# Branch projections as three passes of split weights, merged branch by branch

## The diff under test

The branch weights move from the direct stream into the common split stream: each gate tile (8 blocks) is followed by its branch tile (4 blocks), so a layer has 288 blocks for its 24 merge tiles where it had 192, and the direct stream loses its `proj` units (24 of 36). A branch product becomes three passes per block, which needs a high and a low part of the branch inputs: ScalarE copies the high part of one branch into a buffer `br_hi` that the three branches share in turn, VectorE subtracts to get `br_lo` in place of `br`. For that the merge order becomes branch by branch: all 8 tiles of pooling, then Fourier, then attention. `br_hi` lies where the third staging slot was, so `stage` has two slots. How many units ScalarE and VectorE split ahead is now given by `ahead`.

```diff
-DENSE_STAGE = 3
+DENSE_STAGE = 2
...
-MERGE = [(j, b) for j in range(KD) for b in (1, 2)] + [(j, 0) for j in range(KD)]
+ORDER = (1, 2, 0)
+MERGE = [(j, b) for b in ORDER for j in range(KD)]
...
-        tiles += [(("gate", layer, m), KD) for m in range(KD * BRANCHES)]
+        for m in range(KD * BRANCHES):
+            tiles += [(("gate", layer, m), KD), (("proj", layer, m), KB)]
...
+    def ahead(self, *key):
+
+        last = self.first[key + ("end",)]
+        return last // SPLIT_BLOCKS + (3 if last % SPLIT_BLOCKS == SPLIT_BLOCKS - 1 else 2)
+
...
         for m in range(KD * BRANCHES):
             tile("gate", layer, m)
+            tile("proj", layer, m)
             if m % 4 == 2 and m < 2 * (HEADS - 1):
                 add(("d", direct_at[("head", layer, m // 4 + 1)]))
-            add(("d", direct_at[("proj", layer, m // 2)]))
...
     stage = dense.take("stage", [P, DENSE_STAGE, SPLIT_BLOCKS * P])
+    br_hi = dense.take("br_hi", [P, KB, T], F32R)
...
     br = mixer.take("br", [P, BRANCHES, KB, T])
+    br_lo = Region(br_at).take("br_lo", [P, BRANCHES, KB, T], F32R)
...
+            def branch_hi(b, k):
+
+                if b != ORDER[0]:
+                    act.wait_ge(S("walked"), walk.tile("proj", layer, KD * ORDER.index(b) - 1))
+                if b == 0:
+                    act.wait_ge(S("br_a"), earlier("br_a", layer) + 4 * (k + 1))
+                elif b == 1:
+                    act.wait_ge(S("br_b"), earlier("br_b", layer) + k + 1)
+                else:
+                    act.wait_ge(S("br_c"), earlier("br_c", layer) + GROUPS // 2 * len(streams(layer)))
+                act.activation(br_hi[:, k, lc:T], br[:, b, k, lc:T], ACT.Copy).then_inc(S("br_hi"), 1)
+
...
             pooled(2)
             pooled(3)
+            if layer == 1:
+                act.wait_ge(S("walked"), walk.tile("proj", 0, KD * BRANCHES - 1))
+            for k in range(KB):
+                branch_hi(1, k)
...
             def gate_tanh(m):
 
-                split_hi(walk.units_up_to("gate", layer, m) + 1)
+                split_hi(walk.ahead("proj", layer, m))
                 j, b = MERGE[m]
                 act.wait_ge(S("walked"), walk.tile("gate", layer, m))
                 if m >= 1:
...
+                    if n == second_branch(layer):
+                        for k in range(KB):
+                            branch_hi(2, k)
...
+            for k in range(KB):
+                branch_hi(0, k)
...
+            def branch_lo(b, k):
+
+                dve.wait_ge(S("br_hi"), branch_part(layer, b, k))
+                dve.tensor_tensor(br_lo[:, b, k, lc:T], br[:, b, k, lc:T], br_hi[:, k, lc:T], ALU.subtract).then_inc(S("br_lo"), 1)
+
...
-                dve.wait_ge(S("o_full"), earlier("o_full", layer) + m + 1)
+                dve.wait_ge(S("walked"), walk.tile("proj", layer, m))
...
             def after_merge(m):
-                split_lo(walk.units_up_to("gate", layer, m) + 1)
+                split_lo(walk.ahead("proj", layer, m))
...
+            for k in range(KB):
+                branch_lo(1, k)
             head_rope(0)
...
+                if n == second_branch(layer):
+                    for k in range(KB):
+                        branch_lo(2, k)
...
+            for k in range(KB):
+                branch_lo(0, k)
...
             def branch(m):
 
-                b = MERGE[m][1]
-                slot = direct_unit(("proj", layer, m // 2))
-                if m == 0:
-                    pe.wait_ge(S("br_b"), earlier("br_b", layer) + GROUPS)
-                else:
+                j, b = MERGE[m]
+                if m:
                     pe.wait_ge(S("o_used"), earlier("o_used", layer) + m)
-                if m == BESIDE:
-                    pe.wait_ge(S("br_a"), earlier("br_a", layer) + 2 * HEADS)
                 for k in range(KB):
-                    ins = pe.matmul(ps[1][:, 0:T - lc], dw[:, slot, 4 * (m % 2) + k, :], br[:, b, k, lc:T], start=(k == 0), stop=(k == KB - 1))
-                ins.then_inc(S("o_full"), 1)
+                    if j == 0:
+                        pe.wait_ge(S("br_lo"), branch_part(layer, b, k))
+                    block_passes(ps[1][:, 0:T - lc], ("proj", layer, m), k, br_hi[:, k, lc:T], br_lo[:, b, k, lc:T], k == 0, k == KB - 1)
```

More of the change, by code:

```diff
@@ L305, in direct_stream @@
     for layer in range(DEPTH):
[L306 to L311, removed]
+        out += [("pool", layer), ("v", layer)] + [("head", layer, h) for h in range(HEADS // 2)]
     return out
@@ L323 @@
     "t_full": _ITEMS, "pT": _ITEMS, "pv": _ITEMS, "br_a": 2 * HEADS,
-    "gate": KD * BRANCHES, "o_full": KD * BRANCHES, "o_used": KD * BRANCHES, "y_add": 2 * KD,
+    "gate": KD * BRANCHES, "o_used": KD * BRANCHES, "y_add": 2 * KD, "br_hi": BRANCHES * KB, "br_lo": BRANCHES * KB,
     "y_hi": KD, "y_lo": KD, "x_mix": KD,
@@ L619, in direct_used @@
             return S("v_full"), earlier("v_full", layer) + T // P
-        if kind == "head":
-            return S("qk_full"), qk_full(layer, "q", 2 * rest[0] + 1)
-        return S("o_full"), earlier("o_full", layer) + 2 * (rest[0] + 1)
+        return S("qk_full"), qk_full(layer, "q", 2 * rest[0] + 1)
     def c0(layer):
@@ L637, in items, with branch_part, second_branch @@
         return [(h, q, SEQ if q < 2 else T) for h in range(HEADS) for q in tiles]
+    def branch_part(layer, b, k):
+        return earlier("br_hi", layer) + KB * ORDER.index(b) + k + 1
+    def second_branch(layer):
+        return len(items(layer)) // 2
     def qk_full(layer, what, h):
@@ L2656, in layout @@
             b = _blocks(i["w_in"][key[1]][:, at:at + P])
+        elif kind == "proj":
+            j, br = MERGE[key[2]]
+            b = _blocks(i[("w_oa", "w_ob", "w_oc")[br]][key[1]][:, j * P:(j + 1) * P])
         elif kind == "out":
@@ L2691, in layout @@
                     unit[:, 4 * c + 3, x * NOPE:(x + 1) * NOPE] = k[c]
[L2692 to L2696, removed]
         direct.append(unit)
```

## What the kernel has to compute

```python
def gated_merge(attn_out, pooled, fourier, gate_pre, w_oa, w_ob, w_oc, w_out):
    B, L = attn_out.shape[:2]
    g = jax.nn.sigmoid(gate_pre).reshape(B, L, N_BRANCH, D_MODEL)
    y = (g[:, :, 0] * (attn_out.reshape(B, L, ATTN_W) @ w_oa)
         + g[:, :, 1] * (pooled @ w_ob)
         + g[:, :, 2] * (fourier @ w_oc))
    return y @ w_out

def token_mixer(h_lat, ...):
    p_lat = h_lat @ w_in          # queries, keys/values, pooling, Fourier and gate columns
    ...                           # attention, pooling, Fourier mix
    return gated_merge(attn_l, pool_l, fft_l, p_lat[..., OFF_GATE:] + b_gate, w_oa, w_ob, w_oc, w_out)
```

## Baseline

| | before |
|---|---|
| median of 3 runs | 1758.39 us (1755.55 to 1758.74) |
| profiled execution, its own time | 1756.45 us |
| span of the profile | 1754.7 us |
| busy: PE / DVE / ACT | 1735.5 / 754.6 / 428.3 us |
| PE's share of the chain that ended last | 96% |
| branch products (L2249), share of that chain | 7% |
| split copy to `whi`, ACT L856, x79, mean | 1910 ns |
| split subtraction to `wlo`, DVE L1252, x79, mean | 2327 ns |
| unit to `stage`, x79, 1024 KB, issue to landing | 5.0 us |
| unit to `dw`, x36, 512 KB, issue to landing | 3.9 us |
| PE busy, 146 to 340, 340 to 430, 900 to 1040, 1040 to 1090 us | 194.0 of 194, 90.0 of 90, 140.0 of 140, 50.0 of 50 us |
| mean granted TensorE clock | 0.997 |

### Profiler output for the unedited kernel

One profiled execution on the slowest core, in us unless ns is written; L12 is line 12 of the kernel. 1 busy time (PEld: TensorE's weight loads), 2 busy tenths in 40 slices (PEclk: granted clock), 3 DMA queues, 4 the chain that ended last, 5 costly groups with the idle time before them and its releaser, 6 DMA issues.

```text
span 1754.7 us, 27209 instructions
## 1 busy us (share of the span) xinstructions
PE 1735.5 (99%) x11650; PEld 1082.5 (62%) x11650; DVE 754.6 (43%) x1284; ACT 428.3 (24%) x663; POOL 99.9 (6%) x127
## 2 busy tenths in 40 slices
PE   8999999999999999999999999999999999999997
PEld 6776666667888888888878899433333343333333
DVE  4884444467786754654665555202010202112121
ACT  4434233332332212222544433200000010000001
POOL 0160000010000100100130000000000000000000
PEclk9999999999999999999999999999999999999999
DMA  9622111254355554652233337899999999999996
GB/s 380 207 73 84 56 76 56 91 200 163 116 184 182 195 181 177 235 210 96 84 133 120 145 144 319 333 407 424 425 425 425 425 420 426 426 425 425 426 424 250
DMA packets 75295, 438.48 MB, mean 250 GB/s; under 512 B 9632, under 2 KB 10400, under 8 KB 45344
## 3 DMA queue, kind: packets, MB, share of 16 engines
q1 hardware_dynamic: 63504, 393.67, 56.1%
q0 software_dynamic: 11664, 43.00, 7.2%
HBM read 435.59 MB, written 1.05 MB: 249 GB/s over the span
## 4 chain that ended last, share of the span: by engine, by line
PE 96%; DVE 2%; ACT 1%; issue 0%; DMA 0%; SPq 0%; DVEq 0%; ACTq 0%
PE ps L2475 23%; PE ps L1965 14%; PE ps L1971 14%; PE ps L1968 14%; PE ps L2387 9%; PE ps L2249 7%; PE ps L2392 3%; PE ps L2198 2%; PE ps L2155 2%; PE ps L2224 1%; PE ps L2209 1%; DVE wlo L1252 1%; PE ps L2163 1%; PE ps L2177 1%; PE ps L2418 1%; PE ps L2493 1%
## 5 line engine op out<-in xcount | busy, mean ns | idle before, releaser
L2475 PE MATMUL ps<-estage,xg 128*32 128x448 f32 (+1 forms) x4032 | 402.5, 557 | 0.0
L1965 PE MATMUL ps<-h_hi,whi 128*128 128x512 f32 (+1 forms) x960 | 367.2, 382 | 2.7 <-DVE pf L1429 0.9
L1971 PE MATMUL ps<-h_hi,wlo 128*128 128x512 f32 (+1 forms) x960 | 344.7, 359 | 2.0 <-DVE wlo L1252 2.0
L1968 PE MATMUL ps<-h_lo,whi 128*128 128x512 f32 (+1 forms) x960 | 344.4, 359 | 0.1
L2475 PEld LDWEIGHTS ps<-estage,xg 128*32 128x32 f32 x4032 | 129.9, 110 | 263.1 <-issue 262.0
L1780 DVE TENSOR_TENSOR et<-et,ps 128x224 f32<-128x224 f32 (+1 forms) x63 | 21.6, 394 | 449.6 <-ACT et L1162 449.6
L1252 DVE TENSOR_TENSOR wlo<-stage,whi 128x2048 fp32r<-128x2048 f32 x79 | 183.8, 2327 | 71.6 <-ACT whi L856 71.6
L1965 PEld LDWEIGHTS ps<-h_hi,whi 128*128 128x128 f32 x960 | 181.1, 189 | 41.8 <-issue 11.9
L1968 PEld LDWEIGHTS ps<-h_lo,whi 128*128 128x128 f32 x960 | 181.2, 189 | 37.9 <-issue 10.5
L1971 PEld LDWEIGHTS ps<-h_hi,wlo 128*128 128x128 f32 x960 | 181.0, 189 | 29.9 <-DVE wlo L1252 2.8
L856 ACT ACTIVATE whi<-stage 128x2048 fp32r<-128x2048 f32 x79 | 150.9, 1910 | 155.2 <-PE ps L1971 155.1
(11 more groups left out here) (266 smaller groups left out, 1665.3 us busy)
## 6 DMA issues: line engine op xcount, KB each, us to landing
estage<-in_moe SPq DMA_DIRECT2D x152, 1024.0 KB, 20.4
estage<-in_moe SPq DMA_DIRECT2D x128, 896.0 KB, 22.0
stage<-in_split SPq DMA_DIRECT2D x79, 1024.0 KB, 5.0
gw<-in_mods POOLq DMA_DIRECT2D x80, 512.0 KB, 4.1
dw<-in_direct SPq DMA_DIRECT2D x36, 512.0 KB, 3.9
mw_a<-in_early SPq DMA_DIRECT2D x8, 512.0 KB, 7.7
mw_b<-in_early SPq DMA_DIRECT2D x8, 512.0 KB, 14.5
xT<-in_x SPq DMA_DIRECT2D x4, 512.0 KB, 5.2
```

Of the source, the lines that this page charges most:

```text
L1965: pe.matmul(out, hi, rhs_hi, start=first, stop=False)
L1968: pe.matmul(out, hi, rhs_lo, start=False, stop=False)
L1971: ins = pe.matmul(out, lo, rhs_hi, start=False, stop=last)
L2475: ins = pe.matmul(up_bank(x, c, t)[q * TOK:(q + 1) * TOK, 0:n], xg[:, x % BATCH, kk, t * TOK:(t + 1) * TOK], rows[:, q * n:(q + 1) * n], s ...
```

## A guess before measuring

TensorE was taken to set the pace, with 96% of the chain that ended last. A saving of 24 us less 19 to 20 us of waits left about 4 us: 1754 us, range 1743 to 1768.

## Measured

The kernel now needs 0.81% more time.

| | before | after |
|---|---|---|
| median | 1758.57 us (1755.55 to 1759.5, 4 runs) | 1772.41 us (1770.22 to 1774.16, 4 runs) |
| ratio | | 1.0081, 95% interval 1.0067 to 1.0095 |
| span of the profile | 1754.7 us | 1772.4 us |

The change made the kernel slower by 14 us. The forecast was 1754 us, and the range ended at 1768.

A forecast was written before the change was run, and what follows sets the result against it.

The forecast's parts named there:

- The saving of the products: Merge tiles: branch products as 12 passes of split weights save TensorE 17 us in layer 0, 7 us in layer 1.
- The price: New TensorE waits around the merge tiles, for tanh, pooling weights and branch inputs: 19 to 20 us in sum.
- Tanh behind a split: ScalarE splits before the tanh: about 5 us at tile 19, 2 at tile 23, 2 at layer 1's tiles 18 and 22.
- Pooling weights late in layer 1: Loads for pooling, values and heads stand behind a third gate unit that waits for a slot: some 4 us.
- Copies and subtractions of the branch inputs: Making branch input parts costs 2 to 3 us before attention in layer 0, less at other starts: 6 us.
- The strongest way to slower: Waits within attention stay unfilled and two slots starve layer 1's short units: 1768 us; slower had chance 0.28.

## Afterwards

### Why the prediction was wrong

**The main cause.** The change took some 21 us of work off TensorE (16 in layer 0, 5 in layer 1, measured in the changed kernel with three edits of order) and put 29 us of new waits on it, with a lower clock behind some of them. The waits come from the order in which ScalarE, VectorE and the load queue do the added work. The three edits were these: ScalarE takes the tanh before it splits the next unit, VectorE makes a low part before it merges, and the pooling weights are loaded before the third gate unit. With them together, and the products, the stream and the two slots left as changed, the kernel took 1741.1 us, 31 us less than the changed kernel and 17 us less than the one before.

**The saving of the products was forecast at 24 us, 17 in layer 0 and 7 in layer 1: nearly right.** With the order mended, merge tiles and attention of layer 0 took 16.0 us less than before. There the sum is luck in part: the branch tiles brought 13.7 us, and the gate passes, of which no saving was forecast, 2.9 us, with 0.6 us of a wait left. In layer 1 the branch tiles took 5.1 us and the gate passes 0.4 us less, waits left out.

**The price, what TensorE would have to wait for, was forecast at 19 to 20 us, and this is the step that failed.** By the two profiles it was some 42 us: the span grew by 17.7 us, although the products saved some 21 us and the expert part took 3.4 us less. Two terms that the sum lacked, low parts that come too late and the clock, make up most of the difference. The terms, against the trace:

- *Tanh behind a split, 9 us with the start of the output product.* Confirmed, place by place: 5.1 us behind tile 19 of both layers (5 forecast), 1.3 us behind tiles 18 and 22 of layer 1 (2), 2.0 us at the output products (2), and 1.4 us where attention ends (none). Taking the tanh before the split, with nothing else changed, brought 16.9 us, more than these waits.
- *Pooling weights late in layer 1, 4 us.* Confirmed in kind, too small: 5.8 us of wait, and 1.8 us more in the next stretch. Putting these loads ahead of the third gate unit, with nothing else changed, brought 7.2 us.
- *Copies and subtractions of the branch inputs, 6 us.* Did not happen. The stretch of pooling, Fourier and values in layer 0 takes 20.4 us before and 20.5 us after: VectorE and ScalarE made the first branch's parts while TensorE was on the query and value products, and no wait for a part of any branch input is in the list.
- *Low parts too late.* Not in the sum at all, and the largest of the waits: 15.1 us after, 2.0 us before, 9.8 us of them in the merge tiles of layer 1. The forecast asked in which tiles a unit ends, where ScalarE waits, and not in which a unit begins. A unit used to begin with an even gate tile; behind a merge VectorE had the whole next tile, gate and branch, to make the low part, and in the merge tiles of layer 1 it was done 1.5 to 5.5 us early. With 12 blocks per tile one begins in the middle of the second gate tile and then at the third branch tile of every four. VectorE still makes the low part after the merge of the tile before, but for that branch tile it now has only until the gate product ends; at seven places in the merge tiles of the two layers it was 0.4 to 3 us too late. Making the low part ahead of the merge, with nothing else changed, brought 7.3 us and left 5.9 us of waits for the merge.
- *The clock.* Not in the sum. While TensorE waited for the pooling weights (0.5 us busy of 6.2), the mean granted clock was 0.87 and over the next 8.2 us 0.68, and then 1.00 again; with the loads put ahead it was 1.00 throughout, and the stretch took 14.5 us in place of 16.3. Behind the wait of 3.0 us in the second gate tile of layer 1 eight us ran at 0.64, behind that of 2.6 us in layer 0 seven at 0.78. Worked out from these means, the lower clock behind the three waits cost some 7 us, an estimate. Not every wait brought it: behind that of 2.4 us in layer 1 the clock stayed at 1.00 in this profile and was at 0.79 for eight us in that of the kernel with the loads put ahead. The Trainium skill (TensorE: Matmul & The Clock Gate, Part 1: The HAM clock gate) says that the array's clock has two states, 1.2 GHz after idleness and 2.4 GHz when busy; the trace agrees in part, as the means of 0.64 to 0.78 behind three waits lie between the half and the full clock and stretches without a wait are at 1.00, but the wait of 2.4 us was followed by 1.00.

**The strongest way to slower that was named, 1768 us, was waits within attention that nothing fills and two slots that starve the units of layer 1; half of it was right.** The waits within attention were not filled, though more by low parts than by the tanh. The two slots by themselves cost nothing: the kernel before with two slots in place of three took 1757.5 us, ratio 0.9999 (0.9989 to 1.0009). In the changed kernel the third gate unit, and behind it the pooling weights, did wait for a slot, and loading these weights first removed that wait with two slots.

**What stays open.** Taking the tanh first brought some 6 to 7 us more than the waits it removed. Part is clock: about 1.5 us behind the wait of 2.6 us in layer 0, and most of the 2.7 us in the input products of layer 0, which that edit does not touch. In these input products the changed kernel's profile is 4.8 us longer than before, and with the same products, after other edits, it was 1.6 to 2.6 us longer. Of the 4.8 us, 2.9 lie at their start, where the ten us from 30 to 40 us ran at 0.68 in the one profile and at 1.00 in that of the kernel before; 1.2 lie around a wait of 0.8 us for a low part at 99 us, and 0.7 ahead of the first pooling product. Why the clock and these waits differ from profile to profile there was not tried.

### What to carry to other kernels

When more blocks per tile go into a stream of units, write down for each tile where a unit begins and where one ends, and when each helping engine makes the parts of that unit: an engine that is busy for under half of the span (VectorE, 45%) can still be late at many boundaries. Put the short work that the pacing engine waits for (here the tanh) ahead of long work done in advance (here a 1.9 us copy), in the program order of that engine and of the load queue alike. And a wait of TensorE costs more than its length where the clock falls during it, which it did behind some waits here and not behind others.

### What was not expected of the hardware

The expert part, which the change does not touch, takes 3.4 us less. Of that, 2.1 us are a gap ahead of the last products of the kernel before,

```profile
PE ps L2572 <- issue: 2.1, 1, 2.1
```

for which the profile shows no releaser; it is the same in the kernel before with two slots, and in none of the kernels with the changed product. Its cause was not tried.
